# Pooling's first projections among the last value products, a weight load behind the last turn, and a reordered last tile

## What was changed

Four edits. (1) The projections of pooling groups 3 and 0 for the first 512 tokens (4 chunks) are issued in the four steps after the last scores, each ahead of that step's value product, and no longer after the last value product. (2) The load of w1ct[1] is issued by GpSimd behind the landing of the last turned tile of layer 1's input, and no longer behind the last product of layer 0. (3) In the last tile, ScalarE squares into buffers of its own, VectorE multiplies each bank by the gain ahead of the sum of squares, and three of the four quarters are finished by one multiply-add each; ScalarE scales the first quarter and GpSimd adds it. (4) The read of x1 for a tile is issued one tile sooner, ahead of the wait for the store of the tile before.

```diff
--- before.py
+++ after.py
@@ -89,6 +89,7 @@
 POOL_ORDER = [(pas, tg, gi) for pas in range(2) for tg in (3, 2, 1, 0) for gi in ((3, 0), (2, 1))[pas]]
 POOL_CHUNKS = [(gi, cc, tg) for pas, tg, gi in POOL_ORDER for cc in range(2)]
 CHUNK_AT = {key: m for m, key in enumerate(POOL_CHUNKS)}
+EARLY_U = [("u", gi, cc, 3) for gi in (3, 0) for cc in range(2)]
 GLU_BANKS = ((4, 5), (0, 1), (2, 3))
 GS_OF = (0, 1, 2, 0, 1, 2, 0, 1)
 ORDER1 = list(range(8, 16)) + list(range(8))
@@ -172,6 +173,10 @@
                 f.add(("at", s["id"]), 3)
         for u in UNITS[t]:
             piece(u)
+        if t == N_STEPS:
+            ring["n"] = 0
+        if N_STEPS <= t < N_STEPS + 4:
+            f.add(EARLY_U[t - N_STEPS], turn(0, 6))
         if t >= LV:
             s = STEPS[t - LV]
             if s["first"] and s["q"] in (0, 4, 15, 11):
@@ -179,7 +184,8 @@
     late = None
     for pas, tg, gi in POOL_ORDER:
         for cc in range(2):
-            f.add(("u", gi, cc, tg), turn(0, 6))
+            if ("u", gi, cc, tg) not in EARLY_U:
+                f.add(("u", gi, cc, tg), turn(0, 6))
         if late:
             for oc in range(2):
                 f.add(("pl", *late, oc), 6 + oc)
@@ -375,6 +381,7 @@
         gp1 = place("gpost", [128, 2048], F32, 16416)
         xr1 = [place("xr", [128, 2048], F32, o) for o in (24608, 40992, 49184)]
         tmp1 = [place("tmp", [128, 512], F32, 65600 + 2048 * j) for j in range(4)]
+        sqe = [place("sqe", [128, 512], F32, 73792 + 2048 * j) for j in range(2)]
 
 
         full = sems("full", 8)
@@ -424,6 +431,8 @@
         padd_done = sem("padd_done")
         ptmp_done = sem("ptmp_done")
         pfin_done = sem("pfin_done")
+        pbias_done = sem("pbias_done")
+        pscl_done = sem("pscl_done")
 
         def wo0(dg, fc):
             if dg == 0:
@@ -586,6 +595,11 @@
                         turn_short(s)
                 for u in UNITS[t]:
                     piece(u)
+                if N_STEPS <= t < N_STEPS + 4:
+                    kind, gi, cc, tg = EARLY_U[t - N_STEPS]
+                    if cc == 0:
+                        T.wait_ge(wu_in[gi], 64)
+                    proj(("u", gi, cc, tg), wu[gi], cc * 128, R0, tg)
                 if t >= LV:
                     values(STEPS[t - LV])
 
@@ -605,10 +619,11 @@
 
             late = None
             for pas, tg, gi in POOL_ORDER:
-                if tg == 3:
-                    T.wait_ge(wu_in[gi], 64 if gi in (3, 0) else 16)
+                if tg == 3 and gi in (2, 1):
+                    T.wait_ge(wu_in[gi], 16)
                 for cc in range(2):
-                    proj(("u", gi, cc, tg), wu[gi], cc * 128, R0, tg)
+                    if ("u", gi, cc, tg) not in EARLY_U:
+                        proj(("u", gi, cc, tg), wu[gi], cc * 128, R0, tg)
                 if late:
                     pool_lin(*late)
                 late = (gi, tg)
@@ -926,6 +941,27 @@
             A.wait_ge(yb_done, 32)
             for n in range(16):
                 s4, rs = 32 + 4 * (n % 4), 64 + 2 * (n % 4)
+                if n == 15:
+                    for dg in range(4):
+                        b, f, d = FL["o1", n, dg]
+                        if dg == 3:
+                            A.wait_ge(psum_done, 16)
+                            A.activation(out=stat[:, rs:rs + 1], in_=stat[:, rs:rs + 1], func=AF.Identity, scale=1.0 / D,
+                                         bias=epsc[:, 0:1]).then_inc(pbias_done, 1)
+                        A.wait_ge(full[b], f)
+                        if dg >= 2:
+                            A.wait_ge(psq_done, 4 * n + dg - 1)
+                        A.activation(out=sqe[dg % 2][:], in_=banks[b], func=AF.Square,
+                                     accum_out=stat[:, s4 + dg:s4 + dg + 1]).then_inc(psq_done, 1)
+                    A.wait_ge(psq_done, 64)
+                    A.wait_ge(pbias_done, 1)
+                    A.activation(out=stat[:, rs + 1:rs + 2], in_=stat[:, s4 + 3:s4 + 4], func=AF.Sqrt, scale=1.0 / D,
+                                 bias=stat[:, rs:rs + 1]).then_inc(pstd_done, 1)
+                    A.wait_ge(ptmp_done, 1)
+                    A.wait_ge(prcp_done, 16)
+                    A.activation(out=tmp1[0][:], in_=tmp1[0][:], func=AF.Copy,
+                                 scale=stat[:, rs + 1:rs + 2]).then_inc(pscl_done, 1)
+                    continue
                 for dg in range(4):
                     b, f, d = FL["o1", n, dg]
                     A.wait_ge(full[b], f)
@@ -1228,6 +1264,8 @@
 
             for n in range(16):
                 s4, rs = 32 + 4 * (n % 4), 64 + 2 * (n % 4)
+                if n == 15:
+                    break
                 V.wait_ge(psq_done, 4 * n + 4)
                 V.tensor_reduce(out=stat[:, rs:rs + 1], in_=stat[:, s4:s4 + 4], axis=mybir.AxisListType.X,
                                 op=ADD).then_inc(psum_done, 1)
@@ -1236,25 +1274,33 @@
                 V.wait_ge(prcp_done, n + 1)
                 if n == 0:
                     V.wait_ge(gp1_in, 16)
-                if n < 15:
-                    for dg in range(4):
-                        b, f, d = FL["o1", n, dg]
-                        if dg >= 2:
-                            V.wait_ge(padd_done, 4 * n + dg - 1)
-                        V.scalar_tensor_tensor(out=tmp1[dg % 2][:], in0=banks[b], scalar=stat[:, rs:rs + 1],
-                                               in1=gp1[:, dg * 512:(dg + 1) * 512], op0=MUL,
-                                               op1=MUL).then_inc(drained[b], 1)
-                    continue
-                V.wait_ge(xr1_io[n % 3], 32 * (n // 3) + 16)
                 for dg in range(4):
                     b, f, d = FL["o1", n, dg]
-                    sl = slice(dg * 512, (dg + 1) * 512)
-                    V.scalar_tensor_tensor(out=tmp1[dg][:], in0=banks[b], scalar=stat[:, rs:rs + 1], in1=gp1[:, sl],
-                                           op0=MUL, op1=MUL).then_inc(ptmp_done, 1)
                     if dg >= 2:
-                        V.wait_ge(ptmp_done, dg + 1)
-                        V.tensor_tensor(out=xr1[n % 3][:, sl], in0=xr1[n % 3][:, sl], in1=tmp1[dg][:],
-                                        op=ADD).then_inc(pfin_done, 1)
+                        V.wait_ge(padd_done, 4 * n + dg - 1)
+                    V.scalar_tensor_tensor(out=tmp1[dg % 2][:], in0=banks[b], scalar=stat[:, rs:rs + 1],
+                                           in1=gp1[:, dg * 512:(dg + 1) * 512], op0=MUL,
+                                           op1=MUL).then_inc(drained[b], 1)
+
+            for dg in range(4):
+                b, f, d = FL["o1", 15, dg]
+                if dg == 3:
+                    V.tensor_reduce(out=stat[:, rs:rs + 1], in_=stat[:, s4:s4 + 3], axis=mybir.AxisListType.X,
+                                    op=ADD).then_inc(psum_done, 1)
+                V.wait_ge(psq_done, 61 + dg)
+                if dg < 2:
+                    V.wait_ge(padd_done, 59 + dg)
+                V.tensor_tensor(out=tmp1[dg][:], in0=banks[b], in1=gp1[:, dg * 512:(dg + 1) * 512],
+                                op=MUL).then_inc(ptmp_done, 1)
+            V.wait_ge(pstd_done, 16)
+            V.reciprocal(out=stat[:, rs + 1:rs + 2], in_=stat[:, rs + 1:rs + 2]).then_inc(prcp_done, 1)
+            V.wait_ge(prcp_done, 16)
+            V.wait_ge(xr1_io[15 % 3], 32 * (15 // 3) + 16)
+            V.wait_ge(ptmp_done, 4)
+            for dg in (1, 2, 3):
+                sl = slice(dg * 512, (dg + 1) * 512)
+                V.scalar_tensor_tensor(out=xr1[15 % 3][:, sl], in0=tmp1[dg][:], scalar=stat[:, rs + 1:rs + 2],
+                                       in1=xr1[15 % 3][:, sl], op0=MUL, op1=ADD).then_inc(pfin_done, 1)
 
 
         def gpsimd_program():
@@ -1377,12 +1423,12 @@
                     G.wait_ge(acq_done, gg)
                 G.tensor_tensor(out=acq[:], in0=acq[:], in1=sqs[gg % 2][:], op=ADD).then_inc(acq_done, 1)
 
-            behind_fill(("o0", 15, 3))
-            load(w1ct[1][:], w1c[1], w1c_in[1])
             G.wait_ge(xr0_io[0], 256)
             G.wait_ge(xr0_io[1], 256)
             G.wait_ge(xn1_done, 16)
             G.wait_ge(h1_in[0], 128)
+            G.wait_ge(h1_in[1], 128)
+            load(w1ct[1][:], w1c[1], w1c_in[1])
             for j in range(2):
                 for g in range(4):
                     G.memset(Zt[j][g][:, :, US:US + NDU - 1], 0.0)
@@ -1443,13 +1489,13 @@
 
             for n in range(16):
                 G.wait_ge(xr1_io[n % 3], 32 * (n // 3) + 16)
-                for dg in range(4 if n < 15 else 2):
+                for dg in range(4 if n < 15 else 1):
                     b, f, d = FL["o1", n, dg]
                     sl = slice(dg * 512, (dg + 1) * 512)
                     if n < 15:
                         G.wait_ge(drained[b], d)
                     else:
-                        G.wait_ge(ptmp_done, dg + 1)
+                        G.wait_ge(pscl_done, 1)
```

(18 more changed lines are left out.)

## The program it belongs to

```python
# x: (8, 2048, 2048) float32, one batch element a core
x = x + rms_norm(even_mixer(rms_norm(x, g0)), g1)     # layer 0
x = x + rms_norm(odd_mixer(rms_norm(x, g2)), g3)      # layer 1

def even_mixer(h, ...):
    q, k, v, u, g = split(h @ w_in)
    a  = stick_breaking_attention(q, k, v)            # 8 heads of 128
    po = multiscale_pool(u, pool_w, pool_scale)       # windows 2, 4, 8, 16; groups of 256
    return (concat([a, po]) * silu(g)) @ w_out

def multiscale_pool(u, pool_w, pool_scale):           # per group of 256 channels
    # (mean of the trailing window - token) @ pool_w[group] * pool_scale
    ...

def odd_mixer(h, ...):
    hc, bc, cc, ga, gb, g = split(h @ w_in)
    c_out = bc * conv3(cc * hc)
    d = silu(layer_norm(conv31(ga * sigmoid(gb)) + bias))
    return (concat([c_out, d]) * silu(g)) @ w_out
```

## Baseline

| what | before |
|---|---|
| time, median of 3 runs | 2148.56 us (2144.62 to 2156.06) |
| the profiled execution | 2145.99 us |
| its span, slowest core (5) | 2144.8 us |
| spans of the 8 cores | 2137.4 to 2144.8 us |
| mean granted TensorE clock, by core | 0.997 to 0.999 |
| TensorE matmul busy | 2100.6 us (98%) |
| VectorE busy | 993.5 us (46%) |
| ScalarE busy | 635.9 us (30%) |
| GpSimd busy | 606.7 us (28%) |

### Profiler output for the unedited kernel

How to read it: one execution, slowest core, us unless ns; L and a number is a source line. 1 busy time by engine, 2 the same in 40 slices (tenths; PEclk the granted TensorE clock), 3 DMA queues, 4 the chain that set the end, 5 groups by cost and what they waited for, 6 DMA issues and landing times.

```text
span 2144.8 us, 35385 instructions; the slowest of 8 cores (2137.4 to 2144.8 us)
## 1 busy us (share of the span) xinstructions
PE 2100.6 (98%) x12496; PEld 1086.3 (51%) x12496; DVE 993.5 (46%) x1190; ACT 635.9 (30%) x1298; POOL 606.7 (28%) x651
## 2 busy tenths in 40 slices
PE   5999999999999999999999999999999999999998
PEld 3544566666666444444445555544444444444443
DVE  5500177777777678444434433547323332322222
ACT  4511255555554311233322222443000000012221
POOL 0000066666666401233323433400000000003333
PEclk9999999999999999999999999999999999999999
DMA  9542066666667428776764334464422223364444
GB/s 265 130 69 30 4 97 93 95 95 85 95 91 100 77 40 133 153 198 197 196 172 118 94 84 118 102 191 159 79 40 40 40 40 53 66 117 157 148 147 157
DMA packets 211549, 234.13 MB, mean 109 GB/s; under 512 B 159665, under 2 KB 186801, under 8 KB 195633
## 3 DMA queue, kind: packets, MB, share of 16 engines
q1 hardware_dynamic: 188242, 160.05, 28.7%
q0 software_dynamic: 23136, 71.83, 21.4%
HBM read 215.58 MB, written 50.33 MB: 124 GB/s over the span
## 4 chain that ended last, share of the span: by engine, by line
PE 86%; DMA 8%; POOL 3%; issue 1%; DVE 1%; ACT 1%; SPq 0%; POOLq 0%; ACTq 0%; DVEq 0%
PE ps L451 60%; PE ps L721 10%; DMA xr<-x 6%; PE ps L530 5%; POOL xr L1365 3%; PE ps L575 3%; PE ps L544 3%; PE ps L662 2%; PE ps L642 1%; PE ps L602 1%; DMA wg<-w0g 1%; PE ps L553 1%; PE ps L463 1%; DMA xq<-x 1%; DMA R<-xn 0%
## 5 line engine op out<-in xcount | busy, mean ns | idle before, releaser
L451 PE MATMUL ps<-R,w1s 128*128 128x512 bf16 x2048 | 442.2, 379 | 0.0
L1304 POOL TENSOR_TENSOR At<-Cr 128x512 bf16<-128x512 f32 (+3 forms) x320 | 289.1, 912 | 270.5 <-DVE Cr L1004 235.2
L451 PE MATMUL ps<-R,wg 128*128 128x512 bf16 x1536 | 338.1, 380 | 0.0
L451 PEld LDWEIGHTS ps<-R,w1s 128*128 128x128 bf16 x2048 | 200.4, 98 | 241.6
L451 PE MATMUL ps<-R,wh 128*128 128x512 bf16 x1024 | 251.4, 379 | 0.1
L451 PEld LDWEIGHTS ps<-R,wg 128*128 128x128 bf16 x1536 | 149.4, 98 | 175.3 <-issue 1.4
L451 PE MATMUL ps<-R,w1c 128*128 128x512 bf16 x1024 | 224.3, 379 | 2.7 <-DMA R<-xn 2.7
L1004 DVE TENSOR_TENSOR_SCAN Cr<-ps,Cr,msk 128x512 f32<-128x512 f32 (+2 forms) x192 | 208.0, 1083 | 30.2 <-ACT ps L796 11.5
L796 ACT ACTIVATE ps<-ps 128x512 f32<-128x512 f32 (+3 forms) x320 | 165.2, 521 | 153.0 <-PE ps L544 152.3
L1004 DVE TENSOR_TENSOR_SCAN Cr<-ps,msk 128x512 f32<-128x512 f32 (+3 forms) x128 | 143.2, 1119 | 106.7 <-ACT ps L796 89.8
L642 PE MATMUL ps<-R,R 128*128 128x512 bf16 x768 | 168.5, 379 | 0.0
(11 more groups left out here) (132 smaller groups left out, 2001.4 us busy)
## 6 DMA issues: line engine op xcount, KB each, us to landing
xr<-x SPq DMA_DIRECT2D x16, 1024.0 KB, 8.1
x1s<-xr SPq DMA_DIRECT2D x16, 1024.0 KB, 5.3
w1s<-w1s POOLq DMA_DIRECT2D x8, 2048.0 KB, 15.5
xr<-x1s SPq DMA_DIRECT2D x16, 1024.0 KB, 7.1
out<-xr SPq DMA_DIRECT2D x15, 1024.0 KB, 4.7
wh<-w0h POOLq DMA_DIRECT2D x32, 384.0 KB, 6.1
xt<-x SPq DMA_DIRECT2D x8, 1024.0 KB, 14.6
xq<-x SPq DMA_DIRECT2D x8, 1024.0 KB, 15.7
```

The lines of the kernel that those rows point to most:

```text
L451: ins = T.matmul(banks[b], lhsT=w[:, dc, c0:c0 + 128], rhs=src[:, dc, tg * 512:(tg + 1) * 512], start=(dc == 0), stop=(dc == 15))
L1304: G.tensor_tensor(out=At[t % 5][:, 0:n], in0=C[:, 512 * c:512 * c + n], in1=C[:, 512 * c + 1:512 * c + 1 + n], op=SUB).then_inc(sub_done, 1)
```

## Timing with the edit

Change in run time: +0.34%.

| | before | after |
|---|---|---|
| time, median of 22 runs each | 2147.88 us | 2155.64 us |
| ratio of after to before | | 1.0034, 95% interval 1.0023 to 1.0045 |
| profiled execution | 2145.99 us | 2156.92 us |
| its span, slowest core | 2144.8 us (core 5) | 2155.6 us (core 7) |
| spans of the 8 cores | 2137.4 to 2144.8 us | 2148.1 to 2155.6 us |

The change made the kernel 0.34% slower, 7 to 8 us.

The account below looks back on a forecast made before the run. TensorE, busy for 98% of the span, was taken to bound the kernel. End of attention +8.7, layer boundary +1 and tail -3 sum to +6.7 us: 2148.6 becomes about 2155 us, range 2147 to 2162.

Parts of the forecast that it names:

- The stall: End of attention: TensorE stands still about 10.8 us between last value product and first small pooling product, which comes 7 us later.
- 2 us of waits among the value products: End of attention: moving the pooling projections among the last value products hides some 2 us of waits for turned tiles.
- The clock: Behind the stall at the start of pooling: the clock falls and has to come back, some 1.7 us more lost.
- The layer boundary: Between layers 0 and 1: a wait for a turned tile goes, second convolution weights land later; sum +1 us (0 to +3).
- the wait for the last turned tile: Layer boundary: TensorE's wait of 2.69 us for this tile goes.
- the forecast wait for the weights: Layer boundary: second convolution weights land about 1127, while the projections ahead of them end near 1123.1.
- The last tile: Tail: the last full tile's chain, 2134.95 to 2142.46 before, ends near 2139; sum -3 us.
- the three multiply-adds: Tail, last tile: after the squares and one reciprocal, three multiply-adds of about 0.7 us end near 2139.

## Looking back

### Why the kernel became slower, and where the prediction missed

**The main cause.** The four pooling projections that were moved among the last value products had a job where they stood: 13.8 us of matmuls covered a chain that cannot start before the last value product, because the buffers U share space with attention. That chain is GpSimd's clearing of U, ScalarE's eviction and VectorE's window means of two chunks, and after the change TensorE stands still for its length, 10.1 us on all 8 cores. With the projections put back and the other edits kept, the stall is gone, the stretch from attention's last query/key/value projection to the first small pooling product is 92.9 us against 100.8 of the changed kernel (93.0 before), and the time is about 2145 us, where the kernel before took 2146.8 in the same session. With the projections moved and nothing else changed, the stall is there on all 8 cores and the kernel took 2159 us. With only two of the four moved, the stall fell by exactly their 6.9 us, from 10.1 to 3.2.

**The stall: right in its mechanism, 0.7 us too long.** The prediction had TensorE stand still for 10.8 us: 0.7 for the clearing and the first eviction, then the 10.1 us that passed in the trace of before from the start of the first eviction (753.71) to the small product (763.81). The stall was 10.1 us in all. The 10.1 read from the trace already held the eviction, and its end was not the chain's: VectorE had the means of both chunks at 763.07, and the small product came 0.7 us later, as it stands behind the 64 projections, which ended at 763.97. From the kernel before:

```profile
762.90 0.17 DVE L1069 TENSOR_TENSOR Pt<-tf,U 128x15 bf16<-128x15 f32 x1
```

In both kernels 9.4 us pass from the start of the first eviction to the last of these means. In the changed kernel 0.4 us for the clearing stand ahead of them and 0.4 us to the product behind. The prediction also let 2 us of waits among the value products go, as they did. Its sum put the small product 101.7 us behind the last query/key/value projection, and it came 100.7 to 100.8 us behind it on all cores. So on the core that had been read the loss was 6.1 us where 7.0 were forecast. In the median of the cores it was 7.8, because that core was one of three that had lost 1.7 us to a lowered clock in the kernel before, and the other five had not.

**The clock: right.** A fall of the clock behind the stall was put at 1.7 us; the stage behind it, from the first to the last small pooling product, grew by 1.4 to 2.6 us, median 2.0. The stretches of core 7 after (us, busy time and count by engine, granted clock, DMA share, GB/s):

```profile
758.80:769.00 10.20, 0.10 (x2) 0.08 (x2) 8.81 (x17) 2.07 (x4) 1.79 (x8) 0.71 0.17 27
769.00:775.00 6.00, 6.00 (x19) 2.28 (x20) 4.30 (x10) 0.00 (x0) 0.00 (x0) 0.64 0.00 0
775.00:888.00 113.00, 113.00 (x525) 51.26 (x524) 87.07 (x134) 17.53 (x31) 11.91 (x30) 1.00 0.58 95
```

The granted clock fell during the stall (0.71 in its mean) and was 0.64 on the mean of the 6 us after it, in which only 19 matmuls went through; then it was back at 1.00. The Trainium skill, "TensorE: Matmul & The Clock Gate", section "What's actually happening", says that the array runs at one of two clocks, 1.2 or 2.4 GHz, by how busy TensorE has been. The trace agrees: the matmuls right after the stall start 0.43 us apart, later ones 0.22 (16 in 3.45 us).

**The layer boundary: wrong in its cause, near in its sum.** The prediction let the wait for the last turned tile, 2.69 us on the core that had been read, go, as it did, and had TensorE wait for the second weights instead, +1 us in all. No core of the changed kernel waited for these weights. It missed that moving the projections also restarts the order of the PSUM banks: their first fill had to be in banks 0 to 3, because banks 4 and 5 still hold value products, and so the running order behind it moved by two banks, in the output product of layer 0 too. The first two projections of layer 1 take banks 4 and 5 by a fixed plan. These had held the last but one tile of layer 0, which had long been drained; now they hold the last tile, whose scaling waits for the sum over all four of its banks. This wait was 2.75 us on seven cores and 6.15 on the eighth. With only the bank order put back it was gone on every core, and the time stood 5.2 us above the kernel before (2152.0 against 2146.8) in place of 7.8. Then, and in the kernel with the projections put back, the forecast wait for the weights does appear, 0.6 to 2.5 us: in the changed kernel the bank's wait had hidden it. In stages the boundary cost 2.9 us ahead of the projections and gave 1.4 back in them, +1.5 against a forecast of +1; that the two are near is luck. The line that resets the order stands in the diff; I read it as a detail.

**The last tile: right way, the gain forecast somewhat too large.** Forecast -3 us, measured -2.4 (10.4 to 8.0 us from the last matmul's start to the end). The mis-sized term is the three multiply-adds, taken as 0.7 us each, 2.1 together. They took 3.08 us together, because the last of them took long. The instruction's durations on core 7 (ns, least/median/most), and what GpSimd did beside it:

```profile
L1302 DVE SCALAR_TENSOR_TENSOR xr<-tmp,stat,xr x3: 746/752/1752, 2150.1 to 2151.4; 128x512 f32<-128x512 f32 x3
...
2150.78 1.82 POOL L1499 TENSOR_TENSOR xr<-xr,tmp 128x512 f32<-128x512 f32 x1 [8.77 <-ACT tmp L962]
```

The slow one started at 2151.39, while GpSimd was adding the first quarter. The same is seen in the kernel before, where an addition took 1.75 us while GpSimd was adding, and 0.69 at 2141.77, with GpSimd idle:

```profile
2137.97 2.48 POOL L1453 TENSOR_TENSOR xr<-xr,tmp 128x512 f32<-128x512 f32 x2 [8.66 <-DVE tmp L1252]
...
2139.25 1.75 DVE L1256 TENSOR_TENSOR xr<-xr,tmp 128x512 f32<-128x512 f32 x1
```

In both the slow instruction ended 0.54 us after GpSimd's addition. The multiply-add ahead of it had started 0.05 us before GpSimd's addition; it kept its 0.75 us, and GpSimd's addition took 1.82 us in place of the usual 1.27. The Trainium skill, "GPSIMD Engine Reference", section "Specifications", says that GpSimd shares its interfaces to SBUF with VectorE and that they contend where a VectorE instruction has two SBUF inputs. The traces agree with it (1.75 us against 0.69 to 0.75); it wasn't tried by itself here.

**The total.** Forecast +8.7 + 1 - 3 = +6.7 us, measured +7.8 in the medians of time and +8.8 in the median span of the cores. Of the 2.2 us between the forecast and the sum of the stages (+8.9), 1.1 lie in the stall and the clock (9.8 against 8.7; the median core had lost nothing to the clock before), 0.5 in the boundary and 0.6 in the tail. The time came out at 2155.6 us for a forecast of 2155, and part of that closeness is luck: the boundary was forecast by the wrong wait, and the forecast started from 2148.6 us, where the median over all runs of the kernel before is 2147.9.

### What to carry to other kernels

Before work is moved forward to fill small gaps (here about 2 us), ask what it covers where it stands: follow the next instruction of the bottleneck engine back to what it depends on, and if that chain starts only at a fixed event, keep independent work of its length behind the event. Moving half of it filled the same gaps and cut the stall from 10.1 to 3.2 us, which still left that stretch at 93.8 us against 93.0 with nothing moved. Where PSUM banks or buffers are handed out by a running counter, a move in one stage changes who holds what in all stages behind it, so compare the assignment at each seam where a fixed plan meets the running one.

### What the runs showed of the hardware

- The cost of a short gap at the clock differed from core to core. One stall of 3.2 us cost 1.7 us or more on six cores (granted clock 0.84 in the 10 us behind it on one of them) and nothing on two others (1.00). In the kernel before, two waits of about 1 us among small value products cost 1.7 us on three cores of eight (granted clock 0.70 from 748.3 to 754.0 us on core 5, 1.00 on core 0); with the projections put back, the same two waits cost it on none. So in these executions such a gap had no fixed price, and the slowest core sets the time.
- An elementwise instruction of VectorE with two 128x512 float32 inputs in SBUF took 1.75 us where it started during an addition of GpSimd, and 0.69 to 0.75 us otherwise, on all 8 cores of both kernels. Where it started just ahead of GpSimd's addition, that addition took 1.82 us in place of 1.27.
- The last turned tile landed 9.6 us after its issue on core 5 of the kernel before, where a weight load had been issued 5.4 us ahead of it (1103.65 and 1109.05), and 7.4 to 9.8 us after it over the 8 cores. With the load behind it, it landed 3.6 to 3.9 us after its issue. What that gained went to the load, which then landed later: with the projections put back, TensorE waited 0.8 to 2.2 us for these weights.
